# First projection of a two-layer hybrid block on eight cores: VectorE makes the whole low part of every weight unit, GpSimd none

### What is the reference?

```python
def ada_terms(cond, w, b):
    m = jax.nn.silu(cond) @ w + b
    return jnp.split(m[..., None, :], 6, axis=-1)

def short_conv_mixer(h, w_in, w_conv, w_out):
    b_gate, c_gate, v = jnp.split(h @ w_in, 3, axis=-1)
    return (b_gate * depthwise_conv_centred(c_gate * v, w_conv)) @ w_out

h = modulate(rmsnorm(x, norm1_g[i]), sh1, sc1)
y = short_conv_mixer(h, conv_in_w[j], conv_w[j], conv_out_w[j])
x = x + gt1 * y
x = x + gt2 * squared_relu_mlp(modulate(rmsnorm(x, norm2_g[i]), sh2, sc2), mlp_w1[i], mlp_w2[i])
```

### What does the change do?

For units 4 to 23 `split_columns` gives 0 in place of 320.

```diff
 def split_columns(u):
 
     if u < FIRST:
         return 0
-    if u < U_CONV_OUT:
-        return 320
     if u < U_Q:
         return 0
     return 384
```

### What does the profiler show before the change?

The page is one execution under the profiler, slowest core; times in us unless marked ns, Lnnn a source line. Parts: engine busy times, 40 slices in busy tenths (PEclk is TensorE's granted clock), DMA queues, the critical chain, the costliest instruction groups (busy, mean ns, idle before and its releaser), DMA issues.

```text
span 738.3 us, 9657 instructions; the slowest of 8 cores (735.2 to 738.3 us)
## 1 busy us (share of the span) xinstructions
PE 710.2 (96%) x3658; PEld 584.2 (79%) x3658; DVE 448.8 (61%) x756; ACT 252.7 (34%) x398; POOL 102.7 (14%) x81
## 2 busy tenths in 40 slices
PE   9698999997999999999999999999999999999995
PEld 5477899996978999999999999999877698744332
DVE  4459999998759997567765776666581233330002
ACT  5233333323336532453235322543251333221111
POOL 0002434322002310121012100210020320000000
PEclk9699999998999999999999999999999999999998
DMA  8997558758513777465657898853229871399992
GB/s 249 320 329 249 192 185 255 253 187 263 168 58 87 231 225 229 143 202 168 204 193 216 249 275 239 226 196 115 86 60 315 285 251 58 102 327 341 308 343 103
DMA packets 42957, 156.60 MB, mean 212 GB/s; under 512 B 4768, under 2 KB 5152, under 8 KB 42784
## 3 DMA queue, kind: packets, MB, share of 16 engines
q1 hardware_dynamic: 42768, 155.24, 66.8%
q0 software_dynamic: 144, 0.75, 0.4%
HBM read 155.71 MB, written 0.26 MB: 211 GB/s over the span
## 4 chain that ended last, share of the span: by engine, by line
PE 73%; DVE 15%; issue 5%; DMA 5%; ACT 1%; SPq 1%; POOL 0%; DVEq 0%; ACTq 0%; POOLq 0%
PE ps L734 51%; PE ps L760 8%; DVE ada_products L1112 7%; PE ps L751 6%; DMA raw_w<-wts 2%; DMA ada_pe<-adas 2%; PE ps L647 2%; DVE w_lo L1098 2%; PE ps L766 2%; DVE conv_y L1243 1%; PE ps L622 1%; DVE normed L1203 1%; PE ps L834 1%; PE ps L818 1%; DVE h_lo L1212 1%
## 5 line engine op out<-in xcount | busy, mean ns | idle before, releaser
L734 PE MATMUL ps<-h_hi,w_hi 128*128 128x440 f32 (+1 forms) x480 | 174.4, 366 | 2.9 <-DVE w_lo L1098 2.5
L1098 DVE TENSOR_TENSOR w_lo<-raw_own,w_hi 128x1024 fp32r<-128x1024 f32 (+2 forms) x105 | 135.3, 1291 | 65.4 <-ACT w_hi L892 64.4
L734 PE MATMUL ps<-h_lo,w_hi 128*128 128x440 f32 (+1 forms) x480 | 174.1, 365 | 0.9 <-DVE h_lo L1212 0.3
L1112 DVE CUSTOM_DVE_ANT_0 ada_products<-ada_tiles,silu_rows 128x1024 f32<-128x1024 f32 x128 | 172.5, 1348 | 2.9 <-DVE ada_sums L1112 2.2
L734 PE MATMUL ps<-h_hi,w_lo 128*128 128x440 f32 (+1 forms) x480 | 173.6, 364 | 0.0
L892 ACT ACTIVATE w_hi<-raw_own 128x1024 fp32r<-128x1024 f32 x105 | 109.4, 1051 | 133.4 <-PE ps L734 127.9
L734 PE MATMUL ps<-g_hi,w_hi 128*128 128x440 f32 x320 | 117.1, 366 | 3.8 <-ACT g_hi L942 3.8
L734 PE MATMUL ps<-g_hi,w_lo 128*128 128x440 f32 x320 | 116.9, 365 | 0.0
L734 PE MATMUL ps<-g_lo,w_hi 128*128 128x440 f32 x320 | 116.5, 364 | 0.4 <-POOL g_lo L573 0.4
L734 PEld LDWEIGHTS ps<-h_hi,w_hi 128*128 128x128 f32 x480 | 90.2, 188 | 12.3 <-issue 5.5
L734 PEld LDWEIGHTS ps<-h_lo,w_hi 128*128 128x128 f32 x480 | 89.6, 188 | 9.6 <-DVE h_lo L1212 3.1
(11 more groups left out here) (179 smaller groups left out, 664.2 us busy)
## 6 DMA issues: line engine op xcount, KB each, us to landing
raw_own<-wts SPq DMA_DIRECT2D x120, 512.0 KB, 5.4
ada_tiles<-adas SPq DMA_DIRECT2D x80, 512.0 KB, 4.8
ada_pe<-adas SPq DMA_DIRECT2D x16, 512.0 KB, 18.3
raw_w<-wts SPq DMA_DIRECT2D x16, 512.0 KB, 18.2
raw_h<-wts SPq DMA_DIRECT2D x14, 512.0 KB, 15.9
raw_ada<-wts SPq DMA_DIRECT2D x12, 512.0 KB, 9.5
raw_g<-wts SPq DMA_DIRECT2D x9, 512.0 KB, 14.6
raw_x<-wts SPq DMA_DIRECT2D x9, 512.0 KB, 16.9
```

The source lines that it names most:

```text
L734: mm = pe.matmul(dst[:, 0:tok], narrow(split, u)[:, k, :], act_[:, k, 0:tok], start=(k == 0 and pass_ == 0), stop=(k == KT - 1 and pass_ = ...
L1098: dve.tensor_tensor(*lo_parts(u, split_columns(u), D)).then_inc(lo_done, 1)
L1112: dve.tensor_tensor_reduce(JUNK[:, :], AR[:, n % ADA_SLOTS, :], CB[:, cond, :], 1.0, 0.0, ALU.mult, ALU.add, ACC[:, cond, tile:tile + 1]). ...
```

### How long did it take before?

| | |
|---|---|
| median of 3 runs | 740.27 us (740.01 to 741.57) |
| the profiled execution | 740.22 us, span of its slowest core 738.3 us |
| spans of the eight cores | 735.2 to 738.3 us |
| PE busy | 710.2 us (96%) |
| DVE busy | 448.8 us (61%) |
| ACT busy | 252.7 us (34%) |
| POOL busy | 102.7 us (14%) |

### What was predicted before the run?

PE sets the pace with DVE late behind it at the exit. The slowest core goes from 738.3 to 733.7 (-4.6), less a 0.4 us allowance: -4.2, so 736.0 us, range 733.5 to 738.2.

### Faster or slower?

The kernel now needs 0.79% less time.

The changed kernel takes 734.75 us (median of four runs, 734.08 to 735.27); the kernel before 740.34 beside it. The ratio is 0.9921, with a 95% interval of 0.9904 to 0.9938: 5.6 us faster. The prediction was 736.0, in a range of 733.5 to 738.2. Its profiled execution took 735.27, and the slowest core is now core 0. In some executions, of the kernel before too, some cores run for a long stretch at a granted clock near 0.81 and end later; the medians leave out those that are more than about 1.5% longer by it, and where none are left the spans of the other cores are compared.

A forecast was written before the change was run, and what follows sets the result against it.

The forecast's parts named there:

- What bounds the kernel: First projection, 76 to 162 us: PE and DVE both full; PE sets the pace, DVE is 3.2 us behind at unit 22.
- The price of a POOL pass: Units 4 to 23: each removed pass frees DVE 0.50 to 0.56 us, widening costs 0.34; net 4.0 us at unit 22.
- The entrance: PE's wait for w_lo of unit 5: starts 0.2 us earlier, about 1.9 us stay; with unit 7, -0.5 us.
- The other 0.3 us: Unit 7 starts late behind its w_lo, at 81.74 instead of 81.4; this delay goes.
- The exit: PE's waits for g_hi and g_lo after unit 22: 0.7 and 1.1 us left, g_lo matmul 3.7 us earlier in all.
- The clock: After the exit gap, 176 to 180 us: the granted clock stays full, saving 1.7 us.
- rival 1: The clock still falls on core 7 or another late core: gain only 2.9 us, 737.3; chance 0.14.
- Core 7: Exit on core 7: g_lo matmul 2.5 us earlier, with the clock 4.2, to 733.7, against 5.4 on core 1.
- The allowance of 0.4 us: Set against the slowest core's 4.6 us, as one core may still fall to the low clock: 4.2 left.
- The one on the slower side: POOL does not cause DVE's stretch: DVE gets 6.8 us more, g_lo matmul 6.8 later, 747; rival 2, chance 0.04.
- That the gain is lost in the tail: Tail fed by DMA: weights arrive no earlier, PE stands there 4 us longer, 740; rival 3, chance 0.08.
- rival 4: Both gaps at the exit vanish as well: slowest core 6.3 us less, 734.0 or a little under; chance 0.05.

The follow-up runs named there:

- the first two experiments: Kernel before, DVE making all 1024 columns of units 4 to 23: POOL's subtractions repeated into unused memory, 746.3 us; POOL memsets instead, 734.73 and 734.86 us.
- three kernels in one job: Modulation products moved to later units: from 0, 1 (changed kernel) 742.7 us; from 0, 1, 22, 23 739.8, anew 730.3; same without the change 742.5.

### Why the prediction came out right, and where it was off

- **What bounds the kernel: right.** DVE set the exit. 104.3 us from unit 5 to the g_lo matmul on eight cores with different clocks, and 5.9 more when DVE was given its 6.8 us without relief, show it.
- **The price of a POOL pass: right.** 0.50 to 0.56 us for each pass had been read, 0.34 for DVE's own share. DVE itself came forward as forecast, 4.0 us: after the start of unit 5 it could gate unit 22 at 93.1 us before (core 1), and at 89.0 in the changed kernel (core 2, 158.34 less its idle 0.58, unit 5 from 68.80), 4.1 less. The kernel in which POOL repeats its passes and the changed one differ by 11.5 us, where 10.0 to 11.2 had been put on the passes; part of that is the clock. Between unit 4 and the g_lo matmul alone they differ by 10.0 us (117.9 against 107.9 on the six cores whose clock held).
- **The entrance: right.** The wait for unit 5 went down by 0.2 us and stayed at 1.9, as forecast. The other 0.3 us, the late start of unit 7, went too; they are part of the third line of the table.
- **The exit: right.** Forecast were 0.7 us for g_hi and 1.1 for g_lo. The profile's idle times are 0.6 and 0.8, but the forecast had counted the distance between matmuls less PE's steps, and so counted it is 0.75 and 1.1 on core 2 (167.11, 168.06, 169.56). The g_lo matmul was to come 3.7 us earlier, entrance included; from the start of unit 4 it comes 3.7 earlier on the six cores whose clock held (107.9 against 111.6). DVE waited for PE at unit 22, as said.
- **The clock: right in size, and in part lucky.** 1.7 us had been priced. From the g_lo matmul to the end it is 2.0 less on average; three cores of before had a second fall near 655 us, and against the five without it (562.1) it is 1.75. That the clock would hold in the two short gaps was the point on which rival 1 hung, and it held on all eight cores. But the argument for it, a gap of 2.14 us that had not lowered the clock on core 1, did not carry it: behind waits of 2.1 us the clock of cores 5 and 7 fell in the same execution, and with units 4 to 13 alone it fell at the exit behind 0.8 and 0.8 us.
- **Core 7: the step that failed.** "Core 7 gains less, as its DVE was less behind." DVE was behind by as much as on core 1: it began to gate unit 22 93.1 us after the start of unit 5 on both. PE was what differed. Core 7's clock had fallen from 70.4 us on, just behind the wait for unit 5, and PE came to the gap at the exit 1.2 us later (idle 2.55 us instead of 3.78), hidden behind DVE. That is a matter of the execution, not of the core. In the changed execution it met cores 0 and 1, and core 7 had no such fall and went from 737.9 to 730.2. The allowance of 0.4 us for a fallen clock was right in kind: the slowest core after, core 0, is one of the two that it met, and it cost them 1.6 us (102.3 against 100.8), though at the entrance and not at the exit.
- **The total: 1.4 us more than forecast.** 4.2 us had been forecast, 5.6 were measured; the profiled executions differ by 5.0, and their spans by 4.8, near the 4.6 of the sum before the allowance. The forecast was worked out for two cores of one execution, and which cores are late changes from one to the next. What the slowest core gains over many executions was not worked out, so part of this nearness is luck.
- **Rivals.** The one on the slower side (the stretch is not POOL's) is refuted by the first two experiments. That the gain is lost in the tail is refuted by the last line of the table. The time lies between the forecast (736.0) and rival 4 (734.0), but rival 4's mechanism did not occur: both waits at the exit are still there.

### What carries over to other kernels?

Before work is shared between VectorE and GpSimd, price it on both: here GpSimd's 320 columns cost VectorE 0.5 us and saved it 0.34. Find PE's waits at the ends of a stretch in which both engines look full, and follow them back to the queue that was late; what the wait was worth is its length plus, where the clock falls behind it, what the clock costs. And cut a profile at the same instants on all cores: a stretch that is equally long on all of them, whatever their clock, is set by another engine.

### What did the runs show of the hardware?

- A float32 matmul over 376 columns is recorded as two passes, 0.32 us from start to start (16 of them span 5.22 us), so one takes 0.63 us, where one of 440 columns in fp32r takes 0.2.
- Pairs of cores, from one pair to all four, had a lower mean clock (0.959 to 0.971) in every run of three kernels in one job, and in none of the six runs of one of them in another. In the three profiled executions it was 0.81 from about 655 to 720 us and beyond.
- A wait of 1.9 to 2.1 us in PE's work had the clock fall behind it on some cores and not on others, in one execution of one program (after: on cores 0 and 1 of eight). At the exit it fell behind 0.8 and 0.8 us on one core and held behind 1.5 and 0.8 on another.
- VectorE's product over 128 x 1024 numbers takes 1.22 us beside a GpSimd memset and up to 1.78 beside a GpSimd subtraction of 320 columns.
